# Base sweeps of three blocks moved from GpSimd to VectorE, eight columns behind each of four convolutions

## The chip, the cores and the metric

One Trainium2 chip, all 8 cores. Each core computes the whole history that its own tokens need and writes 256 of the 2048 tokens; nothing is exchanged between cores. The metric is the device time of the slowest core in microseconds (us), median of several runs.

## What is computed

One layer of a hybrid decoder for 2048 tokens of width 1024: an RMS norm with conditioning, one input projection, sliding-window attention beside a gated DeltaNet, a merge, and a SwiGLU. The part that matters here is the DeltaNet. Its keys and values pass a causal convolution of four taps; then each chunk needs the inverse of a unit lower triangular matrix:

```python
def causal_short_conv(x, w):
    ...
    return jax.nn.silu(y)

    kb = k * beta[..., None]
    L = jnp.where(strict, jnp.einsum('bnhid,bnhjd->bnhij', kb, k) * decay, 0.0)
    T = lax.linalg.triangular_solve(L + eye, jnp.broadcast_to(eye, L.shape), left_side=True,
                                    lower=True, unit_diagonal=True)
    u = jnp.einsum('bnhij,bnhjd->bnhid', T, v * beta[..., None])
```

## The kernel before

The history is worked in four blocks b = 0 to 3 of 512 tokens. Stage A of a block (`stage_a(b)`, one on every engine) projects the block onto eight slices of 128 features, u = 0 to 7. These are the keys (u 0 to 3) and values (u 4 to 7) of the four heads. The number of a slice over all blocks is n = 8 b + u. Stages C and B (`stages_c_b`) then run the recurrence of one block interleaved with the chunk products of the next. After block 3 come attention, the branch products and the SwiGLU.

**One slice in stage A.** SyncE loads 512 KB of weights (`load_unit`). ScalarE rounds them to `w_hi` (`high(n+2)`, two slices ahead), and VectorE computes the rest, `w_lo` (`low(n+2)`). TensorE (PE) waits for `w_lo` in `weights_ready(n)` and issues 24 matmuls of 512 columns (`by_feature`, L1625), then four matmuls of the conditioning product (`slab_row_sums`, L1585). ScalarE copies the result out of PSUM (`channel_out(n)`), VectorE applies the other three taps (`conv(n)`, L1189), and ScalarE applies the silu (`channel_silu`).

**The order on each engine is written out by hand**, and an engine works strictly in that order:

- VectorE, slice u: `low(n+2)`; `gate_step(b, u)` (small operations of the gates, in u = 1, 2, 4, 6, 7); `conv(n)`.
- ScalarE, slice u: `high(n+2)`; `channel_out(n)`; `channel_silu(n-1)`, which waits for `conv(n-1)`; `gate_step(b, u)`; and in u = 4 `keep_rows`, which copies a conditioning sum out of its PSUM bank (`ada_sum`, L676). In u = 2 the gate step computes exponentials that VectorE's gate step of u = 2 waits for (L1200), in u = 4 a logarithm.
- PE, slice u: the 24 matmuls, then `slab_row_sums(8 b + u)`. At u = 4 the latter starts a new sum in the bank that `keep_rows` has to have emptied (`pe.wait_ge(ada_kept, ...)`). The slices 5 to 7 stand behind it. After slice 5 comes `decay_sums`, which waits for VectorE's gate step of u = 4.

**The base sweeps.** The triangular matrices of a block are inverted in pieces of 32 x 32. 64 of those lie on 64 partitions (`nt_c`, `inv_c`). `sweep_bases(eng, b, first, count)` takes their columns one after the other; column c is two dependent elementwise operations on 64 x (31-c)(c+1) elements (L428, L431), each behind a drain of the engine. The 31 columns of block b-1 are swept by GpSimd (POOL) during `stage_a(b)`, b = 1 to 3, in one call. The pieces come by DMA (`gather`), the result is stored, transposed by ScalarE (`end_inverse`) and stored again behind stage A, and is first read at the start of the stages C and B behind it (`level_x`). The sweep of block 3 is on VectorE, spread over attention; it isn't changed. Besides the sweeps, GpSimd has in stage A and behind it only single small powers: one for the norm of the next block (`norm_power`), and one for each chunk of keys (`key_root`).

Of the kernel before, what the change touches and what calls it, by code (L numbers as in the profile page):

```python
# [46 lines left out]
BASE = 32  # L47
# [65 lines left out]
def layer_program(nc, x, keep_in, cond, pos, ada_w, ada_bc, g1, g2, qkg, sinks, a_log, dt_bias, conv_w,  # L113
# [305 lines left out]
    def sweep_bases(eng, b, first, count):  # L419

        for c in range(first, min(first + count, BASE - 1)):
            if c == 0:
                eng.wait_ge(begun, b + 1)
                eng.wait_ge(gathered, 16 * (b + 1))
            n, w = BASE - 1 - c, c + 1
            step = tmp_c[:, 0:n * w].rearrange("p (r c) -> p r c", c=w)
            eng.drain()
            eng.tensor_tensor(step, nt_c[:, c, c + 1:BASE].unsqueeze(2).to_broadcast([NBASE * NC, n, w]),  # L428
                              inv_c[:, c:c + 1, 0:w].to_broadcast([NBASE * NC, n, w]), ALU.mult)
            eng.drain()  # L430
            last = eng.tensor_tensor(inv_c[:, c + 1:BASE, 0:w], inv_c[:, c + 1:BASE, 0:w], step, ALU.add)  # L431
            if c == BASE - 2:
                last.then_inc(inverted, 1)

    with nc.Block() as block:
# [103 lines left out]
        @block.gpsimd  # L539
        def _(pool):  # L540
            pool.memset(tri[:, :], 1.0)
            pool.memset(gtm[:, :], 1.0)
            pool.memset(ones[:, :], 1.0)
            pool.memset(ident[:, :], 1.0)
            pool.memset(minus_half[:, :], -0.5)
            pool.memset(plus_half[:, :], 0.5)
            pool.memset(minus_one[:, :], -1.0)
            pool.memset(of_32[:, :], 1.0 / 32)
            pool.memset(m_prev[:, :], 1)
            pool.memset(halo[:, :, :], 0.0)  # L550
            pool.memset(state[:, :, :], 0.0)
            pool.drain()

            def keep_where(ap, pattern, first, mult, op=ALU.is_ge):
                pool.affine_select(out=ap, in_=ap, compare_op=op, fill=0.0, base=first, pattern=pattern, channel_multiplier=mult)

            keep_where(ident[:, :], [[-1, P]], 0, 1, ALU.is_equal)
            keep_where(tri[:, :], [[1, P]], 0, -1)
            keep_where(gtm[:, :], [[-1, P]], -1, 1)
            keep_where(m_prev[:, :], [[1, P]], -1, -1)  # L560
            pool.drain().then_inc(pool_set, 1)

            def low(g):
                pool.wait_ge(w_high, g + 1)
                pool.tensor_tensor(w_lo[g % RING][:, :], w_raw[g % RING][:, :], w_hi[g % RING][:, :].bitcast(fp32), ALU.subtract  # L565
                                   ).then_inc(w_low_pool, 1)

            def norm_power(b):
                pool.wait_ge(n_ms, b + 1)
                pool.tensor_tensor(n_rs[:, :], n_ss[:, :], minus_half[:, 0:NT], ALU.pow).then_inc(n_pow, 1)  # L570

            def key_root(c):
                pool.wait_ge(k_ssq, c + 1)
                pool.tensor_tensor(d_rt[:, :], d_ss[:, :], plus_half[:, :], ALU.pow).then_inc(k_root, 1)  # L574

            norm_power(0)
            for b in range(NB):
                if b:
                    sweep_bases(pool, b - 1, 0, BASE - 1)
                if b < NB - 1:  # L580
                    norm_power(b + 1)
                for t in range(NT):
                    key_root(NT * b + t)

            def attention_power(t):
                n = slice(HEADS if t == 0 else 0, HEADS + KV_HEADS)
                pool.wait_ge(at_ssq, t + 1)
                pool.tensor_tensor(a_rs[:, n], a_ss[:, n], minus_half[:, n], ALU.pow).then_inc(at_rstd, 1)

            def invert_sum(t, g):  # L590
                a_sum = a_sm[:, 4 * g:4 * g + 4]
                pool.wait_ge(exped, 2 * (t - 1) + g + 1)
                pool.tensor_tensor(a_sum, a_sum, minus_one[:, :], ALU.pow).then_inc(summed, 1)

            def out_power(n):
                pool.wait_ge(o_ssq, n + 1)
                pool.tensor_tensor(o_rs[:, :], o_ss[:, :], minus_half[:, 0:DN_HEADS], ALU.pow).then_inc(o_rstd, 1)

            attention_power(0)
            attention_power(1)  # L600
            j = 0
            for t in range(1, NPOS):
                low(FILL_SPLIT + j)
                if t == 1:
                    attention_power(2)
                low(FILL_SPLIT + j + 1)
                invert_sum(t, 0)
                invert_sum(t, 1)
                low(FILL_SPLIT + j + 2)
                low(FILL_SPLIT + j + 3)  # L610
                j += 4
            while j < N_FILL - 3:
                low(FILL_SPLIT + j)
                j += 1

            low(FILL_SPLIT + j)
            out_power(0)
            low(FILL_SPLIT + j + 1)
            low(FILL_SPLIT + j + 2)
            out_power(1)  # L620
            pool.wait_ge(r2_ms, 1)
            pool.tensor_tensor(n_rs[:, 0:OT], n_ss[:, 0:OT], minus_half[:, 0:OT], ALU.pow).then_inc(r2_pow, 1)
# [433 lines left out]
        def _(dve):  # L1056
# [6 lines left out]
            def low(g):  # L1063
                if g >= len(STREAM) or FILL_SPLIT <= g < FILL_SPLIT + N_FILL:
                    return
                dve.wait_ge(w_high, g + 1)
                dve.tensor_tensor(w_lo[g % RING][:, :], w_raw[g % RING][:, :], w_hi[g % RING][:, :].bitcast(fp32), ALU.subtract  # L1067
                                  ).then_inc(w_low, 1)

            def modulation(turn):  # L1070
                v, half = divmod(ADA_PIECE[turn], 2)
                dve.wait_ge(ada_prod, turn + 1)
                dst = (mod_b, mod_a, mod_g)[v % 3][:, v // 3, half * 4:half * 4 + 4]
                dve.tensor_tensor(dst, ada_place, cbias[:, v, half * 4:half * 4 + 4], ALU.add).then_inc(ada_read, 1)
                dve.drain()
                if v % 3 == 1:
                    dve.tensor_scalar(dst, dst, 1.0, None, ALU.add)
                    dve.drain()
                    dve.tensor_tensor(dst, dst, nrm_g[:, v // 3, half * 4:half * 4 + 4], ALU.mult)
                    dve.drain()  # L1080

            def norm_adds(b):
                for k in range(KD):
                    dve.wait_ge(n_sqd, KD * b + k + 1)
                    if k == 0:
                        if b:
                            dve.wait_ge(n_stat, b)
                        dve.tensor_copy(n_acc[:, :], n_sq[:, 0, :]).then_inc(n_added, 1)
                    else:
                        dve.drain()  # L1090
                        dve.tensor_tensor(n_acc[:, :], n_acc[:, :], n_sq[:, k % 2, :], ALU.add).then_inc(n_added, 1)  # L1091
# [81 lines left out]
            def conv(n, c, width):  # L1173

                u = n % KVT
                whole = width == BLK
                if whole:
                    if n >= 2:
                        dve.wait_ge(conv_done, n - 1)
                    dve.tensor_copy(cin[n % 2][:, 0:HALO], halo[:, u, :])  # L1180
                dve.wait_ge(a_evac, n + 1)
                dve.drain()
                if whole:
                    dve.tensor_copy(halo[:, u, :], cin[n % 2][:, BLK:BLK + HALO])
                a = acc[n % 2][:, 0:width]
                for k in range(HALO):
                    if k:
                        dve.drain()
                    last = dve.scalar_tensor_tensor(a, cin[n % 2][:, k:k + width], taps[:, c, k:k + 1], a, ALU.mult, ALU.add)  # L1189
                last.then_inc(conv_done, 1)  # L1190
# [54 lines left out]
            def stage_a(b):  # L1245
                for u in range(KVT):
                    n = KVT * b + u
                    low(n + 2)
                    gate_step(b, u)
                    conv(n, DN_HEADS + u, BLK)  # L1250
                    if u == 5:
                        modulation(ADA_FIRST + 2 * b)
                if b < NB - 1:
                    norm_adds(b + 1)
                    norm_mean(b + 1)
                modulation(ADA_FIRST + 2 * b + 1)
# [863 lines left out]
```

## Time and profile before

| | |
|---|---|
| time, median of 3 runs | 1108.01 us (1107.07 to 1116.35) |
| the profiled execution's own time | 1107.89 us |
| its span on the slowest core (core 6) | 1106.2 us |
| spans of the eight cores | 1093.7 to 1106.2 us |
| busy: PE, VectorE, ScalarE, GpSimd | 78%, 49%, 46%, 18% of the span |
| mean granted TensorE clock, core 6 | 0.842 |

The span runs from the first to the last instruction of the slowest core; the time has 1.7 us more around it. Busy shares are averages over stages with different limits: which engine sets the pace has to be read stage by stage. The granted clock is a share of full speed; 1.0 is 2.4 GHz and 0.5 is 1.2 GHz. In rows of the trace DVE is VectorE, ACT ScalarE, POOL GpSimd.

### The profile page before, as it was taken

The numbers are of one execution on the slowest core, as the hardware profiler recorded it, in microseconds if no ns is written. First come the engines' busy times: TensorE is split into PE (matmuls) and PEld (weight loads), VectorE is DVE, ScalarE is ACT, GpSimd is POOL, SyncE is SP. The second block draws the span as 40 slices with busy tenths as digits, with TensorE's granted clock in tenths as the row PEclk, the third lists the DMA queues.
The fourth block names the chain that finished last, engine by engine and source line by source line (L and its number), as shares of the span: only waits on it lengthen the run. The fifth ranks groups of instructions, "written<-read, shape, count | busy, mean of one in ns | idle before, by whom it ended". The sixth has DMA issues, their size and how long they took to land.

```text
span 1106.2 us, 15278 instructions; the slowest of 8 cores (1093.7 to 1106.2 us)
## 1 busy us (share of the span) xinstructions
PE 858.4 (78%) x5675; PEld 727.2 (66%) x5675; DVE 545.2 (49%) x1127; ACT 504.0 (46%) x1063; POOL 203.4 (18%) x255
## 2 busy tenths in 40 slices
PE   2349834986389983699869796567988889999997
PEld 1136524654377652577548685456888779999997
DVE  2065445474454564454743434882225665555554
ACT  2146447445465445365463245425333345444442
POOL 1000001383000670002830001423341000000000
PEclk9969866889577986569888658878899879999999
DMA  9613340333400444203325200123233435555553
GB/s 271 210 39 124 105 152 0 95 115 124 105 1 10 124 114 120 71 1 96 116 84 148 72 1 20 39 77 95 78 113 119 132 114 175 188 181 182 187 177 113
DMA packets 57515, 118.61 MB, mean 107 GB/s; under 512 B 30432, under 2 KB 31584, under 8 KB 55392
## 3 DMA queue, kind: packets, MB, share of 16 engines
q1 hardware_dynamic: 56864, 117.59, 35.5%
q8 instruction: 45, 0.74, 0.3%
q14 instruction: 30, 0.25, 0.1%
q10 hardware_dynamic: 576, 0.04, 0.0%
HBM read 113.42 MB, written 4.19 MB: 106 GB/s over the span
## 4 chain that ended last, share of the span: by engine, by line
PE 59%; DVE 15%; issue 9%; ACT 9%; DMA 4%; DVEq 3%; POOL 1%; SPq 1%; ACTq 0%; POOLq 0%
PE ps L1625 30%; PE ps L1726 6%; PE ps L2026 6%; DMA w_raw<-in_wstream 4%; PE ps L1585 2%; DVE acc L1189 2%; PE ps L1597 1%; DVE tmp_c L428 1%; ACT t_sq L797 1%; PE ps L1643 1%; PE ps L1718 1%; DVE n_acc L1091 1%; DVE inv_c L431 1%; PE ps L1704 1%; DVE h_lo L1107 1%
## 5 line engine op out<-in xcount | busy, mean ns | idle before, releaser
L1625 PE MATMUL ps<-h_hi,w_hi 128*128 128x256 f32 (+2 forms) x800 | 270.5, 338 | 15.9 <-DVE w_lo L1067 14.2
L1625 PE MATMUL ps<-h_lo,w_hi 128*128 128x256 f32 (+2 forms) x800 | 263.1, 329 | 0.0
L1625 PE MATMUL ps<-h_hi,w_lo 128*128 128x256 f32 (+2 forms) x800 | 262.4, 328 | 0.0
L1067 DVE TENSOR_TENSOR w_lo<-w_raw,w_hi 128x1024 fp32r<-128x1024 f32 x124 | 156.6, 1264 | 98.3 <-ACT w_hi L640 97.9
L640 ACT ACTIVATE w_hi<-w_raw 128x1024 fp32r<-128x1024 f32 x144 | 151.7, 1054 | 110.0 <-PE ps L1625 47.3
L1625 PEld LDWEIGHTS ps<-h_hi,w_hi 128*128 128x128 f32 x800 | 161.2, 202 | 53.2 <-issue 27.0
L1625 PEld LDWEIGHTS ps<-h_hi,w_lo 128*128 128x128 f32 x800 | 160.6, 201 | 11.2
L1625 PEld LDWEIGHTS ps<-h_lo,w_hi 128*128 128x128 f32 x800 | 161.3, 202 | 9.7
L1189 DVE SCALAR_TENSOR_TENSOR acc<-cin,taps,acc 128x512 f32<-128x512 f32 (+1 forms) x108 | 85.6, 792 | 8.5 <-ACT acc L702 3.1
L697 ACT ACTIVATE cin<-ps 128x512 f32<-128x512 f32 x32 | 19.1, 597 | 113.1 <-PE ps L1625 109.8
L431 POOL TENSOR_TENSOR inv_c<-inv_c,tmp_c 64x31 f32<-64x31 f32 (+15 forms) x93 | 64.4, 693 | 13.5 <-issue 0.4
L428 POOL TENSOR_TENSOR tmp_c<-nt_c,inv_c 64x31 f32<-64x31 f32 (+15 forms) x93 | 56.3, 605 | 47.9 <-DMA nt_c<-scratch_nt 34.4
L574 POOL TENSOR_TENSOR d_rt<-d_ss,plus_half 128x4 f32<-128x4 f32 x16 | 16.1, 1008 | 265.8 <-DVE d_ss L1263 265.8
L565 POOL TENSOR_TENSOR w_lo<-w_raw,w_hi 128x1024 fp32r<-128x1024 f32 x20 | 47.8, 2394 | 61.1 <-ACT w_hi L640 61.0
L1585 PE MATMUL ps<-ada_slab,cs 128*32 128x512 f32 x128 | 37.1, 661 | 19.2 <-ACT ada_sum L676 19.2
L2026 PE MATMUL ps<-hid_hi,w_hi 128*128 128x256 f32 x176 | 49.8, 283 | 0.0
L2026 PE MATMUL ps<-hid_lo,w_hi 128*128 128x256 f32 x176 | 49.8, 283 | 0.0
L2026 PE MATMUL ps<-hid_hi,w_lo 128*128 128x256 f32 x176 | 49.8, 283 | 0.0
L655 ACT ACTIVATE h_hi<-xs,mod_bm 128x256 fp32r<-128x256 f32 x64 | 28.0, 498 | 42.0 <-DVE xs L1100 42.0
L1606 PE MATMUL ps<-ones,n_acc 128*128 128x1 f32 x32 | 7.4, 352 | 49.9 <-DVE n_acc L1091 49.9
L1606 PEld LDWEIGHTS ps<-ones,n_acc 128*128 128x128 f32 x32 | 7.1, 328 | 54.2 <-issue 54.2
L570 POOL TENSOR_TENSOR n_rs<-n_ss,minus_half 128x4 f32<-128x4 f32 x4 | 4.1, 1013 | 207.1 <-DVE n_ss L1095 207.1
(303 smaller groups left out, 1603.6 us busy)
## 6 DMA issues: line engine op xcount, KB each, us to landing
w_raw<-in_wstream SPq DMA_DIRECT2D x144, 512.0 KB, 3.7
ada_slab<-in_ada_w SPq DMA_DIRECT2D x32, 512.0 KB, 4.7
xs<-in_x SPq DMA_DIRECT2D x8, 1024.0 KB, 7.4
ada_buf<-in_ada_w SPq DMA_DIRECT2D x8, 1024.0 KB, 22.1
scratch_nt<-ck_nt SPq DMA_DIRECT2D x16, 64.0 KB, 1.9
nt_c<-scratch_nt SPq DMA_DIRECT2D x4, 256.0 KB, 3.6
scratch_t<-inv_c SPq DMA_DIRECT2D x4, 256.0 KB, 6.3
scratch_u<-nt_c SPq DMA_DIRECT2D x4, 256.0 KB, 2.8
```

The source lines that it names most:

```text
L428: eng.tensor_tensor(step, nt_c[:, c, c + 1:BASE].unsqueeze(2).to_broadcast([NBASE * NC, n, w]), inv_c[:, c:c + 1, 0:w].to_broadcast([NBASE ...
L431: last = eng.tensor_tensor(inv_c[:, c + 1:BASE, 0:w], inv_c[:, c + 1:BASE, 0:w], step, ALU.add)
L565: pool.tensor_tensor(w_lo[g % RING][:, :], w_raw[g % RING][:, :], w_hi[g % RING][:, :].bitcast(fp32), ALU.subtract).then_inc(w_low_pool, 1)
L640: act.activation(w_hi[g % RING][:, :], w_raw[g % RING][:, :], ACT.Copy).then_inc(w_high, 1)
L655: last = act.activation(h_hi[:, k, cols], xs[:, k, cols], ACT.Identity, bias=mod_bm[:, HALVES * b + half, k:k + 1])
L697: act.activation(cin[n % 2][:, HALO:HALO + BLK], cols, ACT.Copy)
L1067: dve.tensor_tensor(w_lo[g % RING][:, :], w_raw[g % RING][:, :], w_hi[g % RING][:, :].bitcast(fp32), ALU.subtract).then_inc(w_low, 1)
L1189: last = dve.scalar_tensor_tensor(a, cin[n % 2][:, k:k + width], taps[:, c, k:k + 1], a, ALU.mult, ALU.add)
L1585: last = pe.matmul(bank(ADA)[rows, :], cs[:, k:k + 1].to_broadcast([P, 32]), ada_slab[s % 2][:, k % 2, :], start=(k < 4), stop=(k >= 4))
L1625: last = pe.matmul(dst, w, (lo if part == 1 else hi)(k), start=(first and k == kk[0] and part == 0), stop=(final and k == kk[-1] and part ...
L1726: last = pe.matmul(dst[:, h, :], lhs(h), rhs(h), start=True, stop=True)
L2026: last = pe.matmul(half_bank(4 + k // 2, k % 2), w, (hid_lo if part == 1 else hid_hi)[:, i % 3, :], start=(i == 0 and part == 0 and k % 2 ...
```

## The change

GpSimd's call of `sweep_bases` for the blocks 0 to 2 is gone. VectorE sweeps the same columns in the same stage A, in four calls behind the convolutions of u = 1 to 4: columns 0 to 7, 8 to 15, 16 to 23 and 24 to 30. The condition in the code is `b and u`; for u = 5 to 7 the first column is 32 or more and the loop is empty. The waits for `begun` and `gathered` move with column 0, and the signal `inverted` with column 30.

```diff
@@ -575,8 +575,6 @@
             norm_power(0)
             for b in range(NB):
-                if b:
-                    sweep_bases(pool, b - 1, 0, BASE - 1)
                 if b < NB - 1:
                     norm_power(b + 1)
                 for t in range(NT):
@@ -1248,6 +1246,8 @@
                     low(n + 2)
                     gate_step(b, u)
                     conv(n, DN_HEADS + u, BLK)
+                    if b and u:
+                        sweep_bases(dve, b - 1, 8 * (u - 1), 8)
                     if u == 5:
                         modulation(ADA_FIRST + 2 * b)
```

## Rows read from the trace of the kernel before

**Rows 1.** The page's costliest groups: the sweeps on GpSimd, L428 and L431

```profile
L431 POOL TENSOR_TENSOR inv_c<-inv_c,tmp_c 64x31 f32<-64x31 f32 (+15 forms) x93 | 64.4, 693 | 13.5 <-issue 0.4
L428 POOL TENSOR_TENSOR tmp_c<-nt_c,inv_c 64x31 f32<-64x31 f32 (+15 forms) x93 | 56.3, 605 | 47.9 <-DMA nt_c<-scratch_nt 34.4
```

**Rows 2.** Windows, slices 2-7, blocks 0 and 1: length, PE PEld DVE ACT POOL busy, clock

```profile
93.87:141.11 47.24, 43.44 (x180) 30.24 (x182) 23.73 (x52) 23.55 (x36) 0.00 (x0) 0.93 0.31 101
218.07:267.08 49.01, 43.69 (x180) 30.41 (x182) 31.68 (x52) 23.66 (x36) 35.30 (x50) 0.93 0.31 97
```

**Rows 3.** Chain that ended last, blocks 1 to 3: start us, us, what

```profile
218.07 5.68 PE ps L1625 x24
...
242.35 1.92 PE ps L1585 x4
244.28 7.69 PE ps L1625 x24
251.96 0.98 PE ps L1585 x4
...
370.32 5.68 PE ps L1625 x24
...
394.20 1.92 PE ps L1585 x4
396.12 6.93 PE ps L1625 x24
...
520.82 5.68 PE ps L1625 x24
...
544.90 1.92 PE ps L1585 x4
546.82 6.71 PE ps L1625 x24
```

**Rows 4.** The same chain in block 0: slice 2, and the sums behind slice 4

```profile
93.87 5.67 PE ps L1625 x24
...
116.63 1.92 PE ps L1585 x4
```

**Rows 5.** Timeline of VectorE, block 1: gate step of u = 2 and conv(3)

```profile
227.00 0.42 DVE L1200 TENSOR_SCALAR g_e<-g_e 128x16 f32<-128x16 f32 x1 [5.21 <-ACT g_e L718]
...
236.38 3.25 DVE L1189 SCALAR_TENSOR_TENSOR acc<-cin,taps,acc 128x512 f32<-128x512 f32 x3
```

**Rows 6.** Timeline of VectorE, block 0: gate step of u = 2, low(5), conv(3)

```profile
102.80 0.18 DVE L1200 TENSOR_SCALAR g_e<-g_e 128x16 f32<-128x16 f32 x1 [5.53 <-ACT g_e L718]
...
107.13 1.22 DVE L1067 TENSOR_TENSOR w_lo<-w_raw,w_hi 128x1024 fp32r<-128x1024 f32 x1
...
108.58 2.40 DVE L1189 SCALAR_TENSOR_TENSOR acc<-cin,taps,acc 128x512 f32<-128x512 f32 x3
```

**Rows 7.** Timeline of ScalarE, block 0: the silu of slice 3

```profile
113.93 0.63 ACT L706 ACTIVATE kfeat<-acc 128x512 f32<-128x512 f32 x1
```

**Rows 8.** Timeline of VectorE: the sweep of block 3, parts of it

```profile
724.92 0.41 DVE L428 TENSOR_TENSOR tmp_c<-nt_c,inv_c 64x247 f32<-64x247 f32 x1
...
728.84 0.42 DVE L428 TENSOR_TENSOR tmp_c<-nt_c,inv_c 64x255 f32<-64x255 f32 x1
...
736.09 0.40 DVE L428 TENSOR_TENSOR tmp_c<-nt_c,inv_c 64x240 f32<-64x240 f32 x1
...
739.88 0.35 DVE L428 TENSOR_TENSOR tmp_c<-nt_c,inv_c 64x192 f32<-64x192 f32 x1
...
743.22 0.31 DVE L428 TENSOR_TENSOR tmp_c<-nt_c,inv_c 64x156 f32<-64x156 f32 x1
...
746.88 0.18 DVE L431 TENSOR_TENSOR inv_c<-inv_c,tmp_c 64x31 f32<-64x31 f32 x1
```

**Rows 9.** Timeline of GpSimd, block 1: columns 8 and 16 begin

```profile
222.38 0.56 POOL L428 TENSOR_TENSOR tmp_c<-nt_c,inv_c 64x207 f32<-64x207 f32 x1
...
236.34 0.63 POOL L428 TENSOR_TENSOR tmp_c<-nt_c,inv_c 64x255 f32<-64x255 f32 x1
```

## The prediction

> **What bounds the kernel now.** I read the page first, for what is moved: 93 pairs of operations on GpSimd, 64.4 + 56.3 = 120.7 us busy in three sweeps [rows 1]. Then the windows of stage A, for who sets its pace: in slices 2 to 7 of block 1 PE is busy for 43.7 of 49.0 us, VectorE for 31.7 and GpSimd for 35.3 [rows 2]. GpSimd has room there, and nobody in stage A waits for it. PE sets the pace but for one gap. Third, the chain that ended last: it lies on PE through the slices and leaves it once in each block, ahead of the sums behind slice 4 [rows 3]. A slice with its sums takes 5.68 + 0.98 = 6.66 us, so three slices from 218.07 (slices 2, 3, 4, less the last sums) end at 218.07 + 2 x 6.66 + 5.68 = 237.1 us. The sums follow at 242.35: a gap of 5.3 us. They wait for ScalarE's keep_rows, which stands behind the silu of slice 3, which waits for VectorE's conv(3). So VectorE, at 49% busy over the whole kernel, is on the path at this place, and the change puts work right ahead of it.
>
> Last, the timelines. Block 0 has no sweep beside its stage A and is the control: slices 2 to 7 take 47.2 us there against 49.0 in block 1, and VectorE is busy for 23.7 instead of 31.7 us with the same 52 instructions [rows 2]. Beside the sweep on GpSimd the three taps of conv(3) take 3.25 us instead of 2.40 [rows 5, 6]. So the sweep on GpSimd isn't free: it slows VectorE.
>
> **What the change removes.** The slowing of VectorE. Its price on the path is read from PE: from the start of slice 2 to the sums behind slice 4 block 0 takes 116.63 - 93.87 = 22.76 us [rows 4], blocks 1 to 3 take 24.28, 23.88 and 24.08 us [rows 3]. With the slowing gone and nothing added, 1.52 + 1.12 + 1.32 = 4.0 us would be gained. Taking the sweep off GpSimd brings nothing else: the powers that stood behind it there waited for VectorE in any case.
>
> **What it adds on VectorE.** The cost of columns is read where VectorE sweeps already, start to start, which has the drains in it [rows 8]. A column's size is (31-c)(c+1), so columns 12 to 15 are those of 247, 252, 255 and 256 elements: 728.84 - 724.92 = 3.92 us. Columns 8 to 11 have the sizes 207 to 240, which come again as columns 19 to 22: 739.88 - 736.09 = 3.79 us. The second call therefore costs 7.7 us; on GpSimd the same eight took 236.34 - 222.38 = 13.96 us [rows 9], and these two are the bounds of its price. I take VectorE's own. The third call (columns 16 to 23) has almost the same sizes, some 7.5 us. The last six columns take 747.06 - 743.22 = 3.8 us; the fourth call, with one more, some 4.6 us. The first call has the small sizes, which are those of the fourth and the last of the third: 5.6 us. An estimate from these rows for all 31 columns is 25 us, against 40 on GpSimd.
>
> The Trainium skill (GPSIMD Engine Reference, Engine selection) gives elementwise work on two inputs to VectorE and calls GpSimd about twice as slow. The trace agrees on the price, 7.7 against 14.0 us. As a rule for placing this work it would call the change a gain. The sum by it and by the rows is the same on VectorE; it leaves out who waits for either engine.
>
> **Where each call lies.** One after the other, times of block 1:
>
> - First call, 5.6 us behind conv(1). The next thing that VectorE must do in time is the gate step of u = 2, for which it waits 5.21 us for ScalarE's exponentials [rows 5]. In block 0, undisturbed, the wait is 5.53 us [rows 6]. The call fills it to within 0.1 us: cost on the path 0 to 0.3 us; I take 0. Its data come in time: GpSimd waited for nt_c for 34.4 us in the three blocks, 11.5 in each [rows 1], counted from its last power ahead of stage A, and conv(1) ends behind two slices of PE, 13.3 us, and more.
> - Second call, 7.7 us and 0.1 for the drain ahead of it, behind conv(2). Queued behind it on VectorE are low(5) and conv(3), and for conv(3) waits the silu of slice 3, for that keep_rows, for that PE. This is the one on the path. Undisturbed, conv(3) ends at 108.58 + 2.40 = 111.0 us in block 0, and ScalarE comes to its silu at 113.93 [rows 6, 7]: 3.0 us of slack (2.95). So 7.8 - 3.0 = 4.8 us are exposed in each block.
> - Third call, 7.5 us behind conv(3). Behind it stand low(6), the gate step of u = 4 and conv(4). PE asks for the results of the first two only after slice 5 and its sums. With the shifted times: conv(3) ends at about 242.9, the call at 250.5, low(6) at 251.7, the gate step at 252.5 us. PE starts the sums behind slice 4 at 245.6, slice 5 at 247.5, is through with it at some 254.6 and with its sums and products at 256.5. Cover of 4 us; cost 0.
> - Fourth call, 4.6 us behind conv(4), which ends at 255.2: until 259.8 us. low(7) is done at 261.0; PE wants it after slice 6, at 264. Cost 0. The sweep's result is complete before PE is through with slice 7 (at 267.1 us in block 1 [rows 2], later with the shift), and is stored only behind that, so nothing behind stage A is late.
>
> Would the late low(5) hold PE too? It ends at about 240.2 us and PE asks for it at 247.5. No. The weight loads wait for low as well: the load that waits for low(5) is for slice 8 of the block's count, the first of the next block. Its cover is several slices.
>
> **The sum.** 3 x 4.8 = 14.4 us exposed, less the 4.0 us of slowing that go: +10.4 us. A second way, with block 1's own absolute times: gate step from 227.0, 4.3 us to the end of conv(2) at block 0's speed (102.80 to 107.13), 7.8 for the call, 3.8 for low(5) and conv(3) (107.13 to 111.0), and the 2.7 us from there to PE's sums (conv(3) ended at 236.38 + 3.25 = 239.6, the sums began at 242.35): 245.6, which is 3.3 us later than now. The same offset from slice 2, 27.5 us, against 23.88 and 24.08 in blocks 2 and 3, gives 3.6 and 3.4. Together +10.3 us, which I take. On the profiled execution's own 1107.9 us this is 1118.2 us. Its time lies within 0.2 us of the median of the runs shown, so the same number stands for the median; it is 0.9% above before.
>
> **Rivals.**
>
> *The clock stays low for longer.* PE's gap grows from 5.3 to 8.7 us. After the gap the sums now take 1.92 us where they take 0.98 in the other slices, the lower of the two levels, and slice 5 takes 7.69, 6.93 and 6.71 us instead of 5.68: the clock comes back within it [rows 3]. If the longer gap kept it low through the whole of slice 5, that would be 5.68 x 1.92 / 0.98 = 11.1 us, 3.4 + 4.2 + 4.4 = 12 us more: 1130 us. Against it: block 0 has a gap of only 3.8 us and its sums take the same 1.92 us, so the level had fallen there too, and a longer gap falls no deeper.
>
> *Not slower: the freed port pays for it.* If the sweeps slid into VectorE's idle time (it is idle for half of stage A in block 0), only the gain would be left: 1107.9 - 4.0 = 1103.9 us, within 1%. For it: the slowing is real. Against it: idle time counts only between conv(2) and the silu of slice 3, and there are 3.0 us of it. It decides if the second call costs no more than 3 + 1.3 = 4.3 us; the rows say 7.7. The Trainium skill (SBUF — State Buffer, Who interferes with whom) says that VectorE and GpSimd share a port pair, and that the second of two operations waits until the first is finished. The trace agrees in kind: 3.25 against 2.40 us for three taps. What it would give back is not more than the 4.0 us that the chain shows.
>
> *The sweep on VectorE costs what GpSimd paid.* With 14 us for the second call 6.3 us more are exposed per block: 1118.2 + 19 = 1137 us. Against it are the rows of VectorE itself. Two unbroken stretches of four columns took 3.9 and 3.8 us there [rows 8], and in stage A GpSimd will be idle.
>
> **How the numbers follow.** The chain through the second call: 0.79, with its own range 1114 to 1122 us. (Exposure of 4.8 +- 0.7 us in three blocks, the first call's 0.3, and where in slice 5 the clock comes back: 7.69 against 6.71 us in blocks that are alike.) The clock: 0.10. Relief alone: 0.05. A dearer sweep, or a stall that I don't see: 0.06. A measurement of this kernel can tell about 1% from no change, so the bound is 1119.1 us, inside the likeliest case's range: of its 0.79 I give 0.27 to above. Slower by over 1%: 0.27 + 0.10 + 0.06 = 0.43. Faster by over 1% (below 1096.9) has no worked case: 0.02. Within 1%: 0.55. The range leaves out the two dear cases and half of the relief: 1112 to 1124 us.
>
> **What would show it.** In the new profile: no L428 or L431 on GpSimd; 93 more pairs on VectorE, their second call 7.7 us long; taps of 2.4 us and w_lo of 1.22 us [rows 6] in blocks 1 to 3 as in block 0. On the chain from slice 2 to the sums behind slice 4: 27.4 us in each block instead of 24.1, through VectorE's L428 and L431 of columns 8 to 15. Slice 5 still near 7 us, slices 6 and 7 at 5.7. The rest of the kernel as long as before. I am wrong if VectorE waits less than that, if the clock takes a second slice to come back, or if PE then waits at slice 6 for w_lo or the gates.

## The result and the profile after

The changed kernel takes 1121.2 us (median of 20 runs, 1109.6 to 1163.5) against 1107.9 us (median of 20 runs of the kernel before, 1103.8 to 1128.6). The ratio of the two is 1.0084 with a 95% interval of 1.0058 to 1.0110: slower by more than its uncertainty, by less than 1%. On 1107.9 us that ratio is 1117.2 us; the forecast was 1118.2. The medians lie further apart, by 1.2%: but for one run, the times of the changed kernel fall into two groups, 1109.6 to 1116.3 and 1119.4 to 1124.0 us, and the median lies in the upper one. In some executions the cores of one die show a lower granted clock than the others and take some per cent longer, as in the one of 1163.5 us; such executions are left out of the ratios, and such cores, from where it begins, out of the readings below.

Parts 1 and 5 of the page, the kernel after (core 0):

```profile
PE 860.9 (77%) x5675; PEld 728.1 (65%) x5675; DVE 583.1 (52%) x1313; ACT 504.1 (45%) x1063; POOL 82.5 (7%) x69
...
L1187 DVE SCALAR_TENSOR_TENSOR acc<-cin,taps,acc 128x512 f32<-128x512 f32 (+1 forms) x108 | 77.7, 720 | 8.9 <-ACT acc L700 3.1
...
L431 DVE TENSOR_TENSOR inv_c<-inv_c,tmp_c 64x31 f32<-64x31 f32 (+15 forms) x124 | 50.1, 404 | 10.3 <-issue 1.3
...
L428 DVE TENSOR_TENSOR tmp_c<-nt_c,inv_c 64x31 f32<-64x31 f32 (+15 forms) x124 | 43.4, 350 | 9.9 <-issue 0.6
```

The 93 pairs have moved: 31 + 93 = 124 on VectorE, and GpSimd is left with 69 instructions. VectorE's tap (line 1187, the former L1189) takes 720 ns instead of 792.

The chain of work that ended last, the kernel after, in the three blocks (start us, us, what):

```profile
222.92 5.68 PE ps L1625 x24
...
250.35 1.92 PE ps L1585 x4
252.27 7.53 PE ps L1625 x24
...
262.57 5.68 PE ps L1625 x24
268.25 0.98 PE ps L1585 x4
...
370.52 5.66 PE ps L1625 x24
...
405.57 1.92 PE ps L1585 x4
407.49 6.77 PE ps L1625 x24
...
524.38 5.66 PE ps L1625 x24
...
559.44 1.92 PE ps L1585 x4
561.37 6.61 PE ps L1625 x24
```

These answer to [rows 3]. In block 1 slice 2 starts at 222.92 and the sums behind slice 4 at 250.35: 27.43 us, where the kernel before had 24.28. In the blocks 2 and 3 the chain shows slice 1, whose start is 7.63 us ahead of that of slice 2 (block 1: 215.29 and 222.92); that leaves 27.4 us in both. Slice 5 behind the gap takes 7.53, 6.77 and 6.61 us, as before, and slice 6 and its sums (262.57 and 268.25) follow at the full rate.

Timeline of VectorE, the kernel after, block 1 (core 0; lines 1198, 1187, 1065 are the former L1200, L1189, L1067):

```profile
224.87 0.18 DVE L428 TENSOR_TENSOR tmp_c<-nt_c,inv_c 64x31 f32<-64x31 f32 x1
...
230.32 1.21 DVE L1065 TENSOR_TENSOR w_lo<-w_raw,w_hi 128x1024 fp32r<-128x1024 f32 x1
231.85 0.17 DVE L1198 TENSOR_SCALAR g_e<-g_e 128x16 f32<-128x16 f32 x1 [0.31 <-ACT g_e L716]
...
233.86 2.40 DVE L1187 SCALAR_TENSOR_TENSOR acc<-cin,taps,acc 128x512 f32<-128x512 f32 x3
236.35 0.37 DVE L428 TENSOR_TENSOR tmp_c<-nt_c,inv_c 64x207 f32<-64x207 f32 x1
...
243.78 1.21 DVE L1065 TENSOR_TENSOR w_lo<-w_raw,w_hi 128x1024 fp32r<-128x1024 f32 x1
...
245.22 2.40 DVE L1187 SCALAR_TENSOR_TENSOR acc<-cin,taps,acc 128x512 f32<-128x512 f32 x3
```

The first call has eaten VectorE's wait ahead of the gate step but for 0.31 us [rows 5: 5.21]. The second lies between conv(2) and low(5), 243.78 - 236.35 = 7.4 us. Its eight columns take 7.5 us by themselves; w_lo starts over the end of the last. The taps are back at 2.40 us.

Who then waits for whom, same block: timeline of ScalarE, and below it the line of PE.

```profile
247.65 0.63 ACT L704 ACTIVATE kfeat<-acc 128x512 f32<-128x512 f32 x1 [4.56 <-DVE acc L1187]
248.30 1.28 ACT L722 ACT_TABLE_LOAD   x1
249.59 0.22 ACT L722 ACTIVATE g_l<-g_y 128x16 f32<-128x16 f32 x1
249.71 0.58 ACT L674 ACTIVATE ada_sum<-ps 128x512 f32<-128x512 f32 x1
```

```profile
250.35 1.92 PE L1585 MATMUL ps<-ada_slab,cs 128*32 128x512 f32 x4 [8.47 <-ACT ada_sum L674]
```

ScalarE waits 4.56 us for conv(3) (taps to 245.22 + 2.40 = 247.62), and PE waits 8.47 us for `keep_rows` (L674).

What happened over all cores, from the start times of PE's matmuls in the two profiles. "Stage A" is from the beta and decay product behind slice 0 (L1643) to the decay sums behind slice 5 (L1662), added over the blocks 1 to 3; "recurrences" is from there to the next block's L1643, the two behind the blocks 1 and 2 added.

| mean of 8 cores, us | before | after | difference |
|---|---|---|---|
| first L1643 | 82.0 | 82.4 | +0.4 |
| stage A, blocks 1 to 3 | 141.2 | 151.5 | +10.3 |
| recurrences behind blocks 1 and 2 | 206.0 | 204.9 | -1.1 |
| last decay sums to PE's last matmul | 539.6 | 539.8 | +0.2 |
| PE's last matmul | 1093.0 | 1102.7 | +9.7 |

The sum of the prediction, 10.3 us, stands in the one row that the change touches. The slowest core is another matter. Core 0 after and core 6 before (the slowest of each) have the same recurrences (207.5 us both) and the same rest (544.9 and 544.8); their last matmuls differ by 14.5 us, of which 9.7 are stage A and 6.5 the first L1643, 87.9 against 81.4, ahead of all that was changed; block 0 takes 1.7 less. The recurrence behind block 1 takes 101.1, 103.0 or 104.1 us from core to core, in both kernels, and the slowest core of each profile has the long ones and the longest rest.

### The profile page after: what moved, and what is told of

Read it like the earlier page. It is cut to its first block, busy times and chain, and to the rows that moved or that the text cites. A ratio compares the mean times of both kernels' runs of the same rounds, so it can differ in the third digit from the quotient of the medians.

```text
span 1120.7 us, 15278 instructions; the slowest of 8 cores (1105.0 to 1120.7 us)
## 1 busy us (share of the span) xinstructions
PE 860.9 (77%) x5675; PEld 728.1 (65%) x5675; DVE 583.1 (52%) x1313; ACT 504.1 (45%) x1063; POOL 82.5 (7%) x69
## 4 chain that ended last, share of the span: by engine, by line
PE 57%; DVE 17%; issue 10%; ACT 8%; DMA 3%; DVEq 3%; POOL 1%; SPq 1%; POOLq 0%; ACTq 0%
PE ps L1625 29%; PE ps L1726 6%; PE ps L2026 6%; DVE inv_c L431 3%; DMA w_raw<-in_wstream 3%; DVE tmp_c L428 2%; PE ps L1585 2%; DVE acc L1187 2%; PE ps L1597 2%; ACT t_sq L795 1%; PE ps L1643 1%; DVE h_lo L1105 1%; PE ps L1844 1%; DVE n_acc L1089 1%; DVE xs L1098 1%
## 5 line engine op out<-in xcount | busy, mean ns | idle before, releaser
L1065 DVE TENSOR_TENSOR w_lo<-w_raw,w_hi 128x1024 fp32r<-128x1024 f32 x124 | 151.5, 1223 | 98.1 <-ACT w_hi L638 97.8
L1187 DVE SCALAR_TENSOR_TENSOR acc<-cin,taps,acc 128x512 f32<-128x512 f32 (+1 forms) x108 | 77.7, 720 | 8.9 <-ACT acc L700 3.1
L431 DVE TENSOR_TENSOR inv_c<-inv_c,tmp_c 64x31 f32<-64x31 f32 (+15 forms) x124 | 50.1, 404 | 10.3 <-issue 1.3
L428 DVE TENSOR_TENSOR tmp_c<-nt_c,inv_c 64x31 f32<-64x31 f32 (+15 forms) x124 | 43.4, 350 | 9.9 <-issue 0.6
L1606 PE MATMUL ps<-ones,n_acc 128*128 128x1 f32 x32 | 7.4, 352 | 49.9 <-DVE n_acc L1089 49.9
L1597 PEld LDWEIGHTS ps<-of,ada_sum 128*128 128x128 f32 x96 | 18.3, 283 | 37.1 <-ACT ada_sum L674 33.7
```

The source lines that it names most:

```text
L1597: last = pe.matmul(ada_place[:, k:k + 1], ada_sum[:, k * P:k * P + P], of_32[:, 0:1], start=True, stop=True)
```

## The experiments

The theory: what stands between conv(2) and the silu of slice 3 on VectorE, over 3.0 us, is on the path, and nothing else of the sweeps is. The rivals: VectorE's total work sets the pace; GpSimd's slowing costs the path nothing; a longer gap keeps the clock low for longer. One number separates most of them, read on every core: from PE's first matmul of slice 2 to the sums behind slice 4 ("slice 2 to sums").

### Without the sweeps

```diff
-                    if b and u:
-                        sweep_bases(dve, b - 1, 8 * (u - 1), 8)
+                    if b and u == 4:
+                        sweep_bases(dve, b - 1, 0, 1)
+                        sweep_bases(dve, b - 1, BASE - 2, 1)
```

> Leaves out the columns 1 to 29 of the sweeps of blocks 0 to 2 on every engine (only column 0 and column 30 are done, on VectorE behind slice 4), so the outputs of all later work are other numbers. Measured in each block: from the start of slice 2 on PE to the sums behind slice 4, which is 27.4 us in the changed kernel and 24.3, 23.9, 24.1 us in the kernel before. Theory (4.8 us of the second call exposed, less 1.3 us of slowing by GpSimd): 22.8 us in blocks 1 to 3 as in block 0, so 3 x 4.65 = 14 us under the changed kernel and 4 us (0.4%) under the kernel before. Rival (the slowing by GpSimd costs the path nothing): 24.1 us in blocks 1 to 3 and the time of the kernel before. Taps 2.4 us in all blocks by both.

The chain that ended last, this kernel, core 0, block 1:

```profile
217.75 5.67 PE ps L1626 x24
...
240.51 1.05 PE ps L1586 x4
241.56 7.26 PE ps L1626 x24
```

The run keeps columns 0 and 30 alone, behind slice 4. 240.51 - 217.75 = 22.8 us, and the same in the blocks 2 and 3 on the cores 0 to 3 and in block 1 on all eight. Ratio to the kernel before 0.9965 [0.9918, 1.0012]: the 0.4% of the theory, by itself not told from nothing. The gap shows what the time can't: the slowing by GpSimd was on the path, with 1.3 us per block.

### The same sweeps, none of them ahead of conv(3)

```diff
-                    if b and u:
-                        sweep_bases(dve, b - 1, 8 * (u - 1), 8)
+                    if b:
+                        sweep_bases(dve, b - 1, *{1: (0, 7), 3: (7, 7), 4: (14, 7), 5: (21, 5), 6: (26, 5)}.get(u, (0, 0)))
```

> The sweeps stay on VectorE, but none lies between conv(2) and conv(3): columns 0 to 6 behind conv(1), 7 to 13 behind conv(3), 14 to 20 behind conv(4), 21 to 25 behind conv(5), 26 to 30 behind conv(6). The same 93 pairs of operations as the changed kernel. Theory (only what stands between conv(2) and the silu of slice 3 is on the path): start of slice 2 to the sums behind slice 4 22.8 us, slices 6 and 7 without a gap ahead of them, time 14 us under the changed kernel, ratio to the kernel before 0.996 (1103 to 1105 us). Rival (VectorE's total work in stage A sets the pace, wherever it stands): the 7.7 us come back as gaps ahead of slices 6 or 7, time as the changed kernel, ratio 1.008.

Slice 2 to sums is 22.8 us again, and slices 6 and 7 start without a gap. This comparison gave no ratio, and the spread version was run again:

> The spread version once more, with more rounds: its first comparison gave no interval. Theory: 22.8 us from slice 2 to the sums behind slice 4 on every core, stage A shorter by 1.1 to 1.5 us in blocks 1 to 3 than before the change: ratio 0.996 to the kernel before, 0.987 to the changed kernel. Rival: VectorE's total work counts, ratio 1.008.

Timeline of PE, the second time, core 0, block 1:

```profile
215.51 0.50 PE L1625 MATMUL ps<-h_hi,w_hi 128*128 128x512 f32 x1
...
238.33 1.05 PE L1585 MATMUL ps<-ada_slab,cs 128*32 128x512 f32 x4 [3.79 <-ACT ada_sum L674]
```

The gap is 3.79 us, that of block 0, with all 93 pairs on VectorE. From slice 2 to the sums it is 238.33 - 215.51 = 22.8 us, and the same on every core in every block. Ratio to the kernel before 0.9962 [0.9923, 1.0001], where the theory said 0.996 and the rival 1.008. The changed kernel ran beside it:

> The changed kernel once more, as the reference for the three kernels beside it on the same chip. Start of slice 2 to the sums behind slice 4 27.5 us in blocks 1 to 3 on every core; ratio to the kernel before 1.008 to 1.012.

1.0068 [1.0031, 1.0104], a little under the 1.008 to 1.012 expected, and 27.5 us from slice 2 to the sums on all eight cores in the blocks 1 and 3 and on six of them in block 2. The intervals of the two versions don't touch: VectorE's total isn't the price, the place is.

The distance between the two is smaller than the 14 us expected. As a mean of the eight cores over the runs behind the ratios, the kernel before takes 1101.9 us, the changed one 1111.6 and the spread version 1099.8: 11.8 us. In the profiles stage A of the blocks 1 to 3 gives the whole 13.9 us (137.6 against 151.5), but the recurrences behind the blocks 1 and 2 take 207.9 us against 204.9.

### Four and twelve columns ahead of conv(3)

As the spread version, with another table: `{1: (0, 7), 2: (7, 4), 3: (11, 6), 4: (17, 6), 5: (23, 4), 6: (27, 4)}`.

> As the spread version, but with four columns (7 to 10, sizes 192 to 231) behind conv(2), 3.6 us and 0.1 for the drain. Theory (3.0 us of slack there): 0.7 us exposed, start of slice 2 to the sums behind slice 4 23.5 us. Rival (no slack, each column on the path counts in full): 22.8 + 3.7 = 26.5 us.

And `{1: (0, 7), 2: (7, 12), 3: (19, 6), 4: (25, 6)}`.

> As the spread version, but with twelve columns (7 to 18) behind conv(2), 11.4 us and 0.1 for the drain; the rest behind conv(3) and conv(4). Theory: 11.5 - 3.0 = 8.5 us exposed, start of slice 2 to the sums behind slice 4 31.3 us; slice 5 behind the gap of about 12.5 us still about 7 us. Rival of the clock (a longer gap keeps the lower level for longer): slice 5 at 9 to 11 us.

The timeline of PE with four columns (core 0, block 1), then the chain and the timeline with twelve (core 1, block 1):

```profile
215.95 0.50 PE L1625 MATMUL ps<-h_hi,w_hi 128*128 128x512 f32 x1
...
239.44 1.67 PE L1585 MATMUL ps<-ada_slab,cs 128*32 128x512 f32 x4 [4.45 <-ACT ada_sum L674]
```

```profile
221.91 5.68 PE ps L1625 x24
...
253.10 1.92 PE ps L1585 x4
255.02 7.71 PE ps L1625 x24
```

```profile
253.10 1.92 PE L1585 MATMUL ps<-ada_slab,cs 128*32 128x512 f32 x4 [12.23 <-ACT ada_sum L674]
```

| columns between conv(2) and conv(3) | their time with the drain, expected | measured | slice 2 to sums, expected | measured |
|---|---|---|---|---|
| 0 | 0 | 0 | 22.8 | 22.8 |
| 4 | 3.7 | 3.6 | 23.5 | 23.5 |
| 8 (the change) | 7.8 | 7.6 | 27.5 | 27.5 |
| 12 | 11.5 | 11.4 | 31.3 | 31.3 |

The values of slice 2 to sums are those of every core that is read, within 0.03 us. With the measured times of the columns the line has slope 1 above a foot of 2.9 us: that is the slack between conv(3) and the silu of slice 3. The rival of the clock falls here as well: behind a gap of 12.2 us, against 8.5 and 3.8, slice 5 takes 7.7, 6.7 and 6.4 us in the blocks 1 to 3, no more than behind the short ones.

### PE kept busy in the gap

Matmuls that nobody reads, behind slice 4; first in the changed kernel (36 of them, 16 in block 0), then in the spread version (16 in every block).

```diff
+                    if u == 4:
+                        if b > 1:
+                            pe.wait_ge(s_ready, NT * (b - 1))
+                        for _ in range(36 if b else 16):
+                            pe.matmul(bank(CHAIN), ident_r[:, :], h_hi[:, 0, :], start=True, stop=True)
                     slab_row_sums(KVT * b + u)
```

> The changed kernel with matmuls that nobody reads in PE's gap behind slice 4: 36 of 512 columns in blocks 1 to 3 (8.2 us of the gap of 8.7), 16 in block 0 (3.6 of 3.8), into a PSUM bank that is free in stage A. What is computed stays the same. It measures what the clock costs behind the gap. If the clock falls because PE is idle there: the sums 0.98 us instead of 1.92 and slice 5 5.68 us instead of 6.2 to 7.7, 2 to 3 us less per block and 8 to 11 us in all, while the sums still begin 27.5 us behind slice 2. If the lower level has another cause: both stay as they are.

> The spread version with 16 such matmuls behind slice 4 in each of the four blocks (3.6 us of a gap of 3.8). If the clock stays up: the sums 0.98 us, slice 5 5.68 us, 2 to 2.7 us less per block, 8 to 11 us under the spread version: ratio to the kernel before 0.987 to 0.990, a version faster than both kernels. If what is gained in stage A is lost again in the recurrence behind it (101 to 104 us long, by the clock that it meets), the ratio stays at 0.996.

Timeline of PE, changed kernel with the matmuls, core 7, block 1, then its chain (the 36 matmuls fill the gap of 8.5 us):

```profile
239.48 8.56 PE L1687 MATMUL ps<-h_hi,ident_r 128*128 128x512 f32 x36
248.13 1.05 PE L1585 MATMUL ps<-ada_slab,cs 128*32 128x512 f32 x4
```

```profile
248.13 1.05 PE ps L1585 x4
249.18 5.66 PE ps L1625 x24
```

Slice 2 to sums stays 27.5 us and slice 5 is 5.7 us in all four blocks on all cores. Stage A as defined above takes 48.4 or 48.5 us in each of the blocks 1 to 3, against 49.9, 51.1 and 50.6 on most cores in the changed kernel beside it, and 43.8 instead of 46.4 in block 0: 9 us gained. The time, a single run, was 1114.2 against a median of 1120.3, some 6 us less, and by itself no proof. The two recurrences behind the blocks 1 and 2 took 103.9 + 104.4 us against 101.1 + 103.5: part of the gain was lost there.

The spread version with the matmuls took 1100.7 us (median of 6 runs), ratio to the kernel before 0.9884 [0.9832, 0.9935], as expected: it beats the kernel before and the changed one. Stage A is 43.8 us in every block on every core. Here too the recurrences give something back (105.4 + 104.7 or 103.5 + 107.7 us on most cores, 211.1 in the mean, against 207.9 in the spread version), so that the mean of the cores falls by 5.6 us, to 1094.2, of the 8.7 gained in the stages A. Why the recurrences differ was not tried.

## Why the prediction was right

- **Who is on the path.** Right: VectorE at the one place where PE's chain leaves PE. Four doses put conv(3) there, and their 2.9 us of slack are the 2.95 that were read from block 0.
- **The price of the second call.** Right within 0.2 us: 7.8 us with its drain were forecast, from VectorE's own sweep in another stage, and the timeline of after has 7.5 us for the columns and 0.1 for the drain. The exposure is 27.50 - 22.83 = 4.7 us against 4.8; the sums come 27.5 us behind slice 2, as worked out. GpSimd's price, the upper bound, was out of the question.
- **The gain from the freed GpSimd.** Right: without sweeps the blocks 1 to 3 fall to the 22.8 us of block 0. The 4.0 us were read on core 6; over the eight cores of the kernel before it is 3.7 us. A little less exposure and a little less relief cancel in the sum. Tile w_lo on VectorE, the kernel before and then the kernel after (duration min/median/max):

```profile
L1067 DVE TENSOR_TENSOR w_lo<-w_raw,w_hi x124: 1217/1226/1708, 72.7 to 1093.2; 128x1024 fp32r<-128x1024 f32 x124
```

```profile
L1065 DVE TENSOR_TENSOR w_lo<-w_raw,w_hi x124: 1207/1225/1228, 78.4 to 1107.7; 128x1024 fp32r<-128x1024 f32 x124
```

  The long ones are gone with GpSimd's sweeps. The Trainium skill (SBUF — State Buffer, Who interferes with whom) says that a VectorE operation with two inputs in SBUF and a GpSimd operation that reads SBUF don't run side by side: the second waits until the first is finished; the trace agrees as to who is slowed, by at most 0.5 us for one w_lo.
- **First, third and fourth call at nothing.** Right. The first left 0.31 us of VectorE's wait; slices 6 and 7 start on time.
- **The clock.** The chance of 0.10 for a longer stay at the lower level went to a case that did not come: slice 5 is as long behind 12.2 us of gap as behind 3.8. The gap itself is 8.5 us, as the prediction's own times say (245.6 - 237.1), and not the 8.7 that it states. What the clock costs behind such a gap was in its rows; with PE kept busy a stage A is 1.5 to 2.6 us shorter.
- **The sum.** +10.3 us forecast, +10.3 us in stage A over the eight cores, +9.7 us at PE's last matmul, and +9.7 us again in the mean of the cores over the runs made side by side (1111.6 against 1101.9). What I had not worked out is the slowest core. I summed on one core's chain and took the median to follow it. It went up by 13.3 us while the ratio says 9.3: in many runs of the changed kernel one or two cores end at 1117 to 1122 us and most of the others between 1104 and 1112. In the profile that core is 13.7 us behind the mean of the others, of which 6.3 are its later start, 2.9 its recurrences and 5.8 its rest, all outside what was changed; why it is dearer in the median than in the kernel before stays open. That the median came out inside the range says less for the sum than the stages do.

## What to carry to other kernels

An engine that is idle for half of a stage can still be on the path at one place in it: read the slack at the place where the work is to go, between the two instructions on either side of it, and not the busy share. A stage of the same kernel that runs without the work in question is the best control, for the slack and for what a neighbour engine costs. The same 93 pairs of operations made the kernel 0.7% to 0.8% slower with eight columns at the wrong place; with that place left empty the runs tend to 0.4% faster.

The chain also shows a remedy that was not tried. `keep_rows`, for which PE waits, asks for nothing of VectorE: its own waits are for PE's sums behind slice 3 and for an older product. It stands behind the silu and the gate step only by ScalarE's order, with 1.28 us of ACT_TABLE_LOAD between them. Ahead of the silu it might take VectorE off the path altogether; no run here shows it.

## What the runs showed of the hardware

A gap of PE costs more than its length. Behind 3.8 to 12.2 us of it, slice 5 takes 6.2 to 7.7 us instead of 5.7. In most cases the sums right behind the gap already take 1.92 us instead of 0.98. Behind the gap of 3.8 us in block 1 they still took 1.05 us, the upper of the two levels, and the clock fell only as slice 5 began (7.26 us in the kernel without sweeps). PE had been busy again for about 1 us when it fell. Windows of that kernel, core 0, block 1: length, PE PEld DVE ACT POOL busy, granted clock; the sums, then a part of slice 5:

```profile
240.51:241.40 0.89, 0.89 (x4) 0.14 (x4) 0.82 (x6) 0.89 (x1) 0.00 (x0) 1.00 0.00 0
241.60:244.80 3.20, 3.20 (x8) 2.53 (x9) 2.73 (x8) 0.00 (x0) 0.00 (x0) 0.50 0.54 163
```

Matmuls without use, put into the gap, took all of that away. The Trainium skill (TensorE: Matmul & The Clock Gate, What's actually happening) ties the clock to how busy PE has recently been; the trace agrees: 5.7 against 6.2 to 7.7 us for the same 24 matmuls.
